# One expert load, the bias table's subtraction, a pick and an output half placed elsewhere in a one-core decoder layer

### Which function is being tuned?

```python
# T = 256 tokens, D = 1024, 32 experts, top 4; all in float32
n  = RMSNorm(h);  z = n @ W_in                       # q, k, v, u, v_gate, two branch gates
A  = dilated causal attention (3 groups x 4 heads x 64)
G  = u * (tril(W_s) LN(v) + b)                       # gated MLP over chunks of 128 tokens
h += (sigmoid(g_A) * A W_A + sigmoid(g_G) * G W_G) W_out
logits = RMSNorm(h) @ w_router + b_router;  gate = softmax(top 4)
for each expert e:                                   # on the tokens that chose it
    gu = x @ w_gate_up[e] + b_gate_up[e]
    y  = (glu * sigmoid(1.702 glu) * (lin + 1)) @ w_down[e] + b_down[e]
h += sum of gate * y
h += sigmoid(RMSNorm(h) W_pg) * (p W_pp);  out = RMSNorm(h)
```

### Which lines change?

Four things move. (1) The expert load for slot 2 is issued between the two loads of the gated MLP's output weights, once the attention has read its values. (2) The first subtraction of the bias table goes from GpSimd to VectorE, in two column halves, and ScalarE's first copy is cut in the same halves; the second subtraction stays on GpSimd. (3) The pick of the first pair is made ahead of the routing instead of after the gates. (4) In the last pair, ScalarE evacuates the second output half before the first split of the last gate's weights.

```diff
+BIAS_CUT = [slice(0, 3 * D // 2), slice(3 * D // 2, 3 * D)]
...
         for k in range(n_early):
+            if k == L_GM + 1:
+
+                sp.wait_ge(pv_done, UNITS)
+                moe_load(2, 2, 0)
             if k >= RAW:
                 sp.wait_ge(lo_ready, first_piece[k - RAW + 1])
...
-            if k == FREE:
+            if k in (2, FREE):
                 continue
...
-        for k, rows in enumerate((slice(0, 2 * E), slice(0, E))):
-            pool.wait_ge(bias_part, k + 1)
-            pool.tensor_tensor(work[rows, :], work[rows, :], bias[rows, :], ALU.subtract).then_inc(bias_rest, 1)
+        pool.wait_ge(bias_part, 3)
+        pool.tensor_tensor(work[0:E, :], work[0:E, :], bias[0:E, :], ALU.subtract).then_inc(bias_rest, 1)
...
             if k:
-                eng.wait_ge(bias_rest, k)
+                eng.wait_ge(bias_rest, k + 1)
             else:
                 eng.wait_ge(bias_in, 96)
             rows = slice(0, (3 - k) * E)
-            eng.activation(bias[rows, :], work[rows, :], ACT.Copy).then_inc(bias_part, 1)
+            for part in (BIAS_CUT if k == 0 else [slice(0, 3 * D)]):
+                eng.activation(bias[rows, part], work[rows, part], ACT.Copy).then_inc(bias_part, 1)
...
             eng.activation(ysb[:, 0:BLKN], bank(4), ACT.Copy).then_inc(y_ready, 1)
-            if ends:
-                gate_high(0)
             eng.wait_ge(moe_free, pair * LOADS + (TURN + LOADS))
             eng.activation(ysb[:, BLKN:], bank(5), ACT.Copy).then_inc(y_ready, 1)
             if ends:
+                gate_high(0)
                 gate_high(1)
...
         for p in range(3, W_V):
             low(p)
+            if p == W_V - 2:
+                for k, part in enumerate(BIAS_CUT):
+                    rows = slice(0, 2 * E)
+                    eng.wait_ge(bias_part, k + 1)
+                    eng.tensor_tensor(work[rows, part], work[rows, part], bias[rows, part], ALU.subtract).then_inc(
+                        bias_rest, 1)
...
         eng.wait_ge(small_in, 80)
+        pick_for(0, 0)
         eng.wait_ge(h_ready, 1)
...
         select_gates(0, 0)
-        pick_for(0, 0)
```

More of the change, by code:

```diff
@@ L607, in _ @@
                 if u == 2:
-                    eng.wait_ge(bias_part, 3)
+                    eng.wait_ge(bias_part, 4)
                 for b in range(TB):
@@ L965, in _, with pick_for @@
         eng.wait_ge(gmoe_in, 16)
+        def pick_for(e, q):
+            eng.tensor_copy(picked[:, q, :].rearrange("p (e s) -> p e s", e=2),
+                            pick[:, bass.ds(e, 2)].unsqueeze(2).to_broadcast([3 * E, 2, CAP])).then_inc(pick_ready, 1)
         eng.wait_ge(small_in, 80)
+        pick_for(0, 0)
         eng.wait_ge(h_ready, 1)
@@ L1012, in _ @@
         second_normalised(1)
-        def pick_for(e, q):
-            eng.tensor_copy(picked[:, q, :].rearrange("p (e s) -> p e s", e=2),
-                            pick[:, bass.ds(e, 2)].unsqueeze(2).to_broadcast([3 * E, 2, CAP])).then_inc(pick_ready, 1)
         def select_rows(pair, q):
```

### What did one profiled run look like?

The page is one execution under the profiler, slowest core; times in us unless marked ns, Lnnn a source line. Parts: engine busy times, 40 slices in busy tenths (PEclk is TensorE's granted clock), DMA queues, the critical chain, the costliest instruction groups (busy, mean ns, idle before and its releaser), DMA issues.

```text
span 1178.1 us, 11890 instructions
## 1 busy us (share of the span) xinstructions
PE 1101.6 (94%) x5049; PEld 510.2 (43%) x5049; DVE 295.2 (25%) x403; ACT 234.1 (20%) x301; POOL 29.2 (2%) x36
## 2 busy tenths in 40 slices
PE   6899999999999999999999989898989898999987
PEld 5887887733333333333332323232323232333335
DVE  4465576412111111111111111111112020202035
ACT  4555644301020010101010101020102010101033
POOL 1400000000000000000000000000000000000001
PEclk9999999989999999999999999999999999999999
DMA  9852457989999999999999999999999999999991
GB/s 302 288 215 108 147 214 292 415 342 429 427 435 435 428 427 433 436 429 429 432 434 432 431 432 433 432 431 432 433 433 429 433 432 433 423 428 426 427 399 38
DMA packets 27611, 449.18 MB, mean 381 GB/s; under 512 B 3103, under 2 KB 6843, under 8 KB 9948
## 3 DMA queue, kind: packets, MB, share of 16 engines
q1 hardware_dynamic: 26144, 444.89, 89.8%
q10 hardware_dynamic: 956, 2.36, 0.7%
q0 software_dynamic: 480, 1.47, 0.3%
HBM read 447.64 MB, written 1.07 MB: 381 GB/s over the span
## 4 chain that ended last, share of the span: by engine, by line
PE 68%; DMA 28%; ACT 1%; DVE 1%; issue 1%; SPq 0%; DVEq 0%; POOLq 0%; POOL 0%; ACTq 0%
PE ps L1484 38%; DMA ring<-in_w_moe 25%; PE ps L1157 6%; PE ps L1159 5%; PE ps L1158 5%; PE ps L1440 5%; DMA ring<-in_w_ple_gate 3%; PE ps L1521 1%; PE ps L1562 1%; PE ps L1448 1%; ACT stage L716 1%; DMA ring<-in_w_in 1%; PE ps L1240 1%; PE ps L1491 1%; PE ps L1513 1%
## 5 line engine op out<-in xcount | busy, mean ns | idle before, releaser
L1484 PE MATMUL ps<-ring,xt 128*64 128x512 f32 x2048 | 456.9, 604 | 31.8 <-DMA ring<-in_w_moe 31.7
L1484 PEld LDWEIGHTS ps<-ring,xt 128*64 128x64 f32 x2048 | 145.9, 139 | 335.9 <-issue 285.2
L1484 PE MATMUL ps<-ring,stage 128*64 128x512 f32 x1024 | 227.0, 595 | 9.5 <-ACT stage L716 9.0
L1484 PEld LDWEIGHTS ps<-ring,stage 128*64 128x64 f32 x1024 | 73.6, 137 | 140.5 <-issue 136.6
L1084 DVE TENSOR_SCALAR work<-ps 128x512 f32<-128x512 f32 x32 | 22.0, 687 | 448.8 <-PE ps L1484 448.8
L711 ACT ACTIVATE work<-work 128x512 f32<-128x512 f32 x32 | 20.0, 626 | 522.5 <-DVE work L1084 522.5
L1098 DVE TENSOR_TENSOR h<-h,ps 128x1024 f32<-128x1024 f32 x30 | 36.6, 1221 | 258.7 <-PE ps L1562 258.2
L805 DVE TENSOR_TENSOR w_lo<-ring,w_hi 128x2048 fp32r<-128x2048 f32 (+1 forms) x29 | 69.0, 2380 | 47.4 <-ACT w_hi L534 47.4
L1157 PE MATMUL ps<-w_hi,x_hi 128*128 128x512 f32 (+1 forms) x160 | 62.1, 388 | 0.2 <-issue 0.2
L1158 PE MATMUL ps<-w_hi,x_lo 128*128 128x512 f32 (+1 forms) x160 | 60.8, 380 | 0.0
L1159 PE MATMUL ps<-w_lo,x_hi 128*128 128x512 f32 (+1 forms) x160 | 60.8, 380 | 0.0
(11 more groups left out here) (198 smaller groups left out, 817.0 us busy)
## 6 DMA issues: line engine op xcount, KB each, us to landing
ring<-in_w_moe SPq DMA_DIRECT2D x72, 4096.0 KB, 27.9
ring<-in_w_moe SPq DMA_DIRECT2D x47, 2048.0 KB, 20.6
ring<-in_w_in SPq DMA_DIRECT2D x10, 2048.0 KB, 8.0
ring<-in_w_out SPq DMA_DIRECT2D x2, 2048.0 KB, 7.3
ring<-in_w_ple_gate SPq DMA_DIRECT2D x4, 1024.0 KB, 29.5
ring<-in_w_in SPq DMA_DIRECT2D x3, 1024.0 KB, 11.1
ring<-in_w_gmlp_out SPq DMA_DIRECT2D x1, 2048.0 KB, 7.8
ring<-in_w_moe SPq DMA_DIRECT2D x2, 1024.0 KB, 30.6
```

The source lines that it names most:

```text
L1484: last = eng.matmul(o[r, :], x[:, r], w[:, e, cw, n0:n0 + BLKN], start=False, stop=stop, skip_group_check=True)
```

### What were the times without the change?

| what | value |
|---|---|
| median of 3 runs | 1179.28 us |
| profiled execution, own time | 1179.89 us |
| its span in the profile | 1178.1 us |
| TensorE matmul busy | 1101.6 us, 94% |
| VectorE, ScalarE, GpSimd busy | 295.2, 234.1, 29.2 us |
| loaded and stored over DMA | 449.18 MB, mean 381 GB/s |

### Did it help?

The kernel now needs 0.77% less time.

The changed kernel took 1169.49 us (median of 4 runs, 1169.13 to 1171.46) against 1179.34 us for the kernel before (4 runs); the ratio is 0.9923, with a 95% interval of 0.9903 to 0.9943, that is 9.1 us less (6.7 to 11.4; the two medians alone differ by 9.9 us). The profiled execution took 1171.46 us against 1179.89, its span 1169.7 us against 1178.1.

A forecast was written before the change was run, and what follows sets the result against it. From about 244 us the weight stream was taken to bound the kernel. Saving: 4.1 us earlier start plus 1.4 us clock, 5.5 us (about 3.5 if the clock falls); moved load little, other parts nothing. Predicted 1174.2 us, range 1170.8 to 1178.0.

The forecast's parts named there:

- the end moves with the restart of the weight stream: From about 244 us: the load left once the ring is full is unchanged, so TensorE freeing slot 0 sets the end.
- the early pick saves 5.5 us: Before the first expert products: they start 4.1 us earlier, clock saves some 1.4 us; about 3.5 us if it still falls.
- the bias subtraction brings nothing: In the early stages: the subtraction lies beside a TensorE that is busy throughout, so moving it saves nothing.
- the moved load saves little: Ring fill: 4.9 us of stream mostly lengthens the slot wait; matters a little because the fill would otherwise end at 240.1 us.
- the earlier output half brings nothing: Last pair: the output half is followed by a VectorE that waits for the first gate split anyway; no gain.
- the load could make the kernel slower by pushing the second output weights back: Output-weight loads: pushed back 4.9 us, TensorE waits in a stage without slack, stream starts no earlier; 1181 us.

### Why the prediction had the main gain right and missed the rest

The main cause of the faster time is the early pick of the first pair, that is, of the selector without which TensorE cannot begin the pair's bias products and the expert products behind them. With the pick alone put back behind the gate arithmetic, the kernel took 1176.66 us; the kernel with the early pick, and only the output halves in their old order (which changes nothing, see below), took 1170.86 us on the same chip. That is 5.8 us. The second cause is the bias table's subtraction, taken off GpSimd. The 9.1 us of the result (a ratio of 0.9923 to 1179.34 us, from four runs of each kernel) were measured apart from these variants. Beside them the kernel before took 1177.17 us (median of 19), so that the gain there was only 6.3 us. No run isolates how much of the other 2.8 us is due to the bias table and how much to the chip or to scatter.

**That the end moves with the restart of the weight stream: right.** The first refill, the first load that waits for a slot freed by the expert products, was issued 9.57 us earlier (234.75 instead of 244.32 us) and the first gate split at the end (ScalarE's first work on the last gate's weights, when the expert products are done) began 8.38 us earlier (1132.66 instead of 1141.04 us). The 1.2 us between them lie in some 897 us of stream. The variants narrow them down: from the first refill to the first gate split it takes 897.8 to 897.9 us in the three kernels that have both the early pick and the moved load, and 896.7 to 897.0 us in the five that lack one of them or both. So the two moves together cost about 1 us there; by what mechanism stays open.

**That the early pick saves 5.5 us (4.1 from the wait and the bias products, 1.4 from the clock) if the clock holds: right.** The two traces show 4.34 and 1.57 us, 5.9 in all. Before, TensorE stood still from 233.93 to 237.27 us, and the granted clock was 0.50 from 236 to 242 us (1.2 GHz). After, it goes from the transposes straight into the bias products, and the granted clock is 1.00 throughout.

**That the bias subtraction brings nothing, as it lies beside a TensorE that is busy throughout: wrong, and this is the step that failed.** TensorE was not busy throughout. In the profile of before it stood still for 3.53 us up to 49.77 us and then had a clock of 0.50 to 0.75 in the four windows from 51 to 55 us, which costs by estimate 0.45 + 0.50 + 0.50 + 0.25 = 1.7 us more. The reason was GpSimd: its subtraction of the bias table ran from 41.46 to 47.51 us, and the low part of a weight piece, for which TensorE waits and which VectorE began at 43.69 us, ended only at 49.66 us, though it is 2.29 us of work. With the subtraction on VectorE (3.41 us, at a time when it had room) that hole is gone. A smaller one of 1.4 us is new near 59 us, where the second subtraction, still on GpSimd, holds up a later low part (5.17 us). The sum, 3.5 + 1.7 - 1.4 = 3.8 us, is near the 3.66 us by which the later stages start earlier in the two traces. Halving GpSimd's subtraction in the kernel before, with nothing else changed (the other half is left out), brought the low part to 2.29 us, closed the hole and brought the time from 1177.97 to 1175.79 us. The term is not the same in each execution. With the subtraction back on GpSimd in the kernel after, the hole was 1.98 us, since ScalarE had not waited for the bias table and GpSimd started at 39.74 us; that kernel took 1172.61 us, 1.8 us above the 1170.86 us of the same chip. The bias changes alone, in the kernel before, brought 1.5 us (1177.97 to 1176.48 us). On the chip where the pick was put back, all that was left of the change brought 0.5 us (1177.17 to 1176.66 us). So the missing term is 3.7 us in the two profiled executions of before and after, and 0.5 to 2.2 us by the medians on the later chips. Added to the 5.5 us that were forecast, the 3.7 us make 9.2 us, near the 9.1 us measured; that this closeness holds beyond these two executions is not shown.

The Trainium skill, in "SBUF — State Buffer", section "Who interferes with whom", says that a VectorE instruction with two inputs in SBUF contends with a GpSimd instruction that reads SBUF, and that the order of issue decides who blocks. Both orders of this case agree: VectorE second ended 2.15 us after GpSimd, and GpSimd second took 8.06 us instead of 6.08.

**That the moved load saves little: right, and still overrated.** It was given a small part with the early start, because the fill of the ring would otherwise end after the restart of the stream. It does end after it: put back, the fill runs into the refill. But with the load put back the kernel took 1170.50 us, no more than the 1170.86 us with it moved. Nor is it a whole load (4.9 us of stream) that the move has put ahead at that moment: from 180 to 233 us the DMA moved 391 GB/s with the load put back and 361 GB/s with it moved. Of the 2.1 MB, 1.6 MB are caught up by then. Either way the stream restarts when TensorE frees the first slot, at 233.76 and 233.72 us.

**That the earlier output half brings nothing: right.** With the old order the kernel took 1170.86 us, and the stretch from the first gate split to the end was 37.06 us against 37.04 in the kernel after.

**That the load could make the kernel slower by pushing the second output weights back: not in that way.** TensorE is busy 19.76 of 20 us from 140 to 160 us, and 20.00 of 20 us from 160 to 180 us, in both kernels. But with the early pick the traces show a cost: with the load put back, the first gate split came at 1130.72 us instead of 1131.54 us, though the first refill was issued at the same time, within 0.04 us. The medians (1170.50 and 1170.86 us) don't separate the two.

### What carries over to other kernels?

Ahead of a stage that is bound by its loads, the time that counts is when the first slot of a full buffer comes free; look there for small work that waits behind something it does not need, and count the clock that the wait costs. A load moved ahead in a fill that ends in idle time brought nothing here; judge such a move by when the stream restarts, not by how early the ring is full. Before an engine is called busy throughout, read it in windows of a microsecond or so: a mean of 26.47 of 30 us hid the hole, and an operation that takes 5.97 us where its siblings take 2.29 names the neighbour that runs beside it.

### What did the runs show that was not expected?

- A GpSimd subtraction with its operands in SBUF stops a VectorE subtraction altogether: in the eight kernels profiled, each low part of 2.3 us that began beside one took 4.07 to 5.97 us, and each ended 2.15 or 2.16 us after GpSimd did. With VectorE first, GpSimd took longer by about what VectorE had left: 1.98 us longer where 2.15 us of the low part were left, and 0.43 us longer (6.51 us, against 6.08 us where nothing met it) where 0.58 us were left. The hold-up does not appear as a wait: the low part is shown as running, and TensorE's hole has no releaser.
- The kernels with the whole first subtraction on GpSimd scatter more: the kernel before took 1174.99 to 1185.16 us (19 runs) and the kernel after with the subtraction back on GpSimd 1170.98 to 1178.23 us (10 runs), while with the subtraction on VectorE and the late pick it was 1175.51 to 1177.34 us (10 runs), all on one chip. On the other chip the kernel before took 1175.59 to 1184.45 us (19 runs), and with the bias changes alone 1174.78 to 1178.38 us (10 runs). That GpSimd's subtraction starts when a load lands, at 41.46 us in one trace and at 39.73 us in another, is a likely part of it, which no run isolates.
